# Eight modulation chunks moved into attention units, and weight splits placed ahead of the silu

## The chip, the core and the metric

One NeuronCore of a Trainium2 chip runs the whole kernel. Its engines work side by side and meet through semaphores: TensorE (PE, matmuls and transposes, with its weight loads shown as PEld), VectorE (DVE), ScalarE (ACT), GpSimd (POOL), and SyncE (SP), which here only issues DMAs. Time is that of the device in microseconds, the median of the runs.

## The reference, cut to what matters

Two transformer blocks follow one another on 256 tokens of width 1024, in float32. The first block is feed-forward, attention, feed-forward, and an embedding gate. The second has two layers; each takes its shifts, scales and gates from a modulation vector:

```python
swiglu(x, w_gu, w_down): g, u = split(x @ w_gu); return (silu(g) * u) @ w_down
# second block, layer = 0, 1; x is the 256 tokens, ctx 256 tokens of context
mod   = silu(c)     @ w_mod[layer] + b_mod[layer]      # 1024 x 6144, six parts of 1024
mod_c = silu(c_ctx) @ w_mod[layer] + b_mod[layer]
shift1, scale1, gate1, shift2, scale2, gate2 = split(mod, 6)
h = rms_norm(x, norm_mix) * (1 + scale1) + shift1
q, k, v, hy, g = split(h @ w_in[layer]);  attn = attention(q, k and v of ctx and x); hyo = hyena(hy)
x = x + gate1 * ((sigmoid(g_a) * (attn @ w_o_attn) + sigmoid(g_h) * (hyo @ w_o_hyena)) @ w_out)
x = x + gate2 * swiglu(rms_norm(x, norm_ffn) * (1 + scale2) + shift2, w_gate_up, w_down)
# layer 0 does the same for ctx; ctx attends to its own 256 keys only
```

## The kernel before

**Weights.** All weights stream through a ring of three slots, one chunk of 1 MB (128 x 2048) after the other in a fixed order over the whole kernel (`STAGES`, `FIRST`). SP loads a chunk with two DMAs of 512 KB into `RAW` when DVE has split the chunk three before it (`lo_done`). ACT rounds it to `WHI` (`split_w`, line 684), when PE has finished the chunk three before (`pe_done`); DVE writes the rest to `WLO` (line 1108). PE multiplies with both: activations are likewise two parts, and a product is three matmuls, or, in `by_pairs`, two (line 1769 with 512 columns, 1770 with 256).

**Order.** Each engine has its own program, written out by hand. `steps` runs a body over the chunks of a stage: body j handles the result of chunk j, and calls `split_w` for chunk j + `AHEAD` (2). Whatever an engine waits for holds up all that stands behind it in its program.

**Gate-and-up of the first block** (`ffn1_gu`, `ffn2_gu`, 22 chunks each, PE's `gate_up`). For chunk j, ACT copies half of the PSUM result to `GU` (line 768, `gu_lo`), DVE adds the other half (1279, `gu_sum`) and multiplies by the inverse root mean square (1281, `gu`), ACT applies silu to the gate (770, `sil`), and DVE multiplies gate and up to the hidden tile `HB1` (1284, `h`). PE waits for `gu_sum` of three chunks before, as a PSUM region comes round. In `silus1` (ACT) and `hidden1` (DVE) the split of chunk j + 2 stands first in the body, ahead of this sequence; for j = 0 the norm's root (`norm_std`) and its reciprocal (`norm_row`) follow the split. The squares of the norm are summed over tiles by three POOL additions (`add_squares`, line 616) and then by a matmul (`norm_sum_added`, 1905), which PE does after chunk 0 in ffn1 and after chunk 1 in ffn2. In ffn1, DVE's body 0 ends with `later_parameters` (copies of parameters, `EXT` for the bias table at line 1251); PE's `context`, eight transposes (1950) after chunk 1, waits for them, and chunk 2 waits for `EXT`. The last body starts with the split of the first hidden tiles (`first_hidden`), for which the down projection waits (`hs_lo`).

**Modulation.** `w_mod` is 1024 x 6144 for each of two layers, 48 chunks of 128 x 2048, numbered over layer, third (`r`) and row tile. A chunk is multiplied by a 128 x 32 tile of `SC`, in which two columns hold silu of c and c_ctx: four products of 512 columns, one for each quarter of the PSUM partitions, which the trace shows as eight matmuls of line 1869. All of them add up in one PSUM bank; the rows are copied out (`mod_rows`), transposed by PE (`mod_turn`, four transposes, 1847) and added to the bias by DVE (`mod_columns`, `mod_sums`). Chunks 0 to 39 (`MAIN`) are spread over the first block: ten in ffn1's gate-and-up, one after a weight chunk each (bodies 7 to 16), others around the attention, and 32 to 39, which are the second third of layer 1 (gate1 and shift2), in ffn2's gate-and-up (bodies 6 to 13). SP loads each with one DMA of 1 MB (`mod_load`). The last eight, 40 to 47, are done by `late_modulation` in bank 1 at the start of the second layer, with rows in `MROW2` and `late_columns` on DVE.

**Attention of the second block, first layer.** After the hyena convolution (`forward`, `spectra`, `inverse`, `convolved`) come 16 units: 0 to 7 are the heads of the tokens with 512 keys, 8 to 15 the heads of the context with 256 keys. PE's iteration u computes the scores of unit u + 1 (`scores2`, lines 2318 and 2320), the values of unit u - 1 (`values`, 2330, which waits for `PT`), and transposes the probabilities of unit u (2352). DVE takes the maxima (1533) and scales, ACT does the exponentials (999) and copies the transposed probabilities to `PT` (1020). Scores of even units lie in banks 0 and 1, of odd ones in 2 and 3; with 256 keys only 0 and 2 are used. Then come two chunks of the hyena output (`oh`), and `mix`, four groups of three chunks, into whose first and last group the second layer's filter network (`network`, `taps`) is put. SP's loads for the first group of mix are issued ahead of the attention, those of the second after it.

Of the kernel before, what the change touches and what calls it, by code (L numbers as in the profile page):

```python
# [34 lines left out]
P = 128  # L35
D = 1024
KT = D // P
TX = 256
# [134 lines left out]
HALVES = 0  # L173
# [54 lines left out]
def two_blocks_kernel(nc, d):  # L228

    with ExitStack() as ctx:  # L230
# [53 lines left out]
        MROW2 = at("MROW2", [P, 512], 142 * K)  # L284
        SQ1, SQ2 = at("SQ1", [P, KT, TX], A), at("SQ2", [P, KT, TB], A)
# [148 lines left out]
        def _(sp):  # L434
# [31 lines left out]

            def late_load(n):

                if n == 0:
                    sp.wait_ge(S("pe_done"), FIRST["dn0"])  # L470
                elif n == 1:
                    sp.wait_ge(S("hs_lo"), 3 * (FT // 2))
                elif n == 5:
                    sp.wait_ge(S("h"), 3 * FT)
                    sp.wait_ge(S("late"), 160)
                elif n == 6:
                    sp.wait_ge(S("pe_done"), FIRST["dn0"])
                src = d["w_mod_2"][1][P * n:P * n + P, 4096:6144]
                sp.dma_start(MLATE[n][:, :, :], src.rearrange("p (b n) -> p b n", b=4)).then_inc(S(f"mod_raw{n}"), 16)
# [80 lines left out]
            for layer in range(2):  # L560
# [21 lines left out]
                mix(None, 0)  # L582
                with sp.Fori(0, 3) as i:
                    mix(i, 1)
# [90 lines left out]
        def _(act):  # L675
# [82 lines left out]
            def silus1(stage, inst, pre):  # L758
                def body(i, j, c):
                    if i is None and j == FT - 1:  # L760
                        first_hidden(inst, HB1, SHI1, TX)
                    split_w(i, c + AHEAD)
                    if i is None and j == 0:
                        norm_std(pre, 2)
# [3 lines left out]
                    act.activation(GU[:, j % RING, :, :], ringw(j)[:, :, TX:TB], ACT.Copy).then_inc(S("gu_lo"), 1)  # L768
                    act.wait_ge(S("gu"), lin(i, 3, FT * inst + j + 1))
# [156 lines left out]
            for layer in range(2):  # L926
# [96 lines left out]

                act.wait_ge(S("b_o"), u0 + len(units))
# [77 lines left out]
        def _(dve):  # L1102
# [164 lines left out]
            for inst, (pre, post) in enumerate(((0, 1), (4, 5))):  # L1267
                f = f"ffn{inst + 1}"

                def hidden1(i, j, c):  # L1270
                    if i is None and j == FT - 1:
                        first_hidden(inst, HB1, SHI1, SLO1, TX)
                    if i is None and j == 0:
                        split_w(i, c + AHEAD)
                        norm_row(pre, 2)
                    else:
                        split_w(i, c + AHEAD)
                    dve.wait_ge(S("gu_lo"), lin(i, 3, FT * inst + j + 1))
                    dve.tensor_tensor(GU[:, j % RING, :, :], ringw(j)[:, :, 0:TX], GU[:, j % RING, :, :], ALU.add).then_inc(S("gu_sum"), 1)
                    dve.wait_ge(S("gu_sum"), lin(i, 3, FT * inst + j + 1))  # L1280
                    dve.tensor_tensor(GU[:, j % RING, :, :], GU[:, j % RING, :, :], over_tiles(RT[:, 0:TX], 2), ALU.mult)\  # L1281
                       .then_inc(S("gu"), 1)
                    dve.wait_ge(S("sil"), lin(i, 3, FT * inst + j + 1))
# [166 lines left out]
            for layer in range(2):  # L1450
# [3 lines left out]
                for q in range(6):  # L1454
                    split_w(None, FIRST[f"qkv{layer}"] + q + AHEAD)
                    if q in (1, 2) and layer == 1:

                        ctx_low(2, range(4 * q - 4, 4 * q))
                    if q == 3 and layer == 1:
                        late_columns(1, 2, 2)  # L1460
                        dve.wait_ge(S("mod_ev"), 12)
                        gain_columns(1, 1)
# [173 lines left out]
                def mix(i, m):  # L1636
# [25 lines left out]
                    if layer == 0 and m == 0:  # L1662
                        network(1, 2)
                mix(None, 0)
# [60 lines left out]
        def _(pe):  # L1725
# [71 lines left out]
            def taps(layer, t):  # L1797

                if t == 0:
                    pe.wait_ge(S("f_h"), 3 * layer + 3)  # L1800
                else:
# [48 lines left out]
            def late_modulation(*ns):  # L1850

                for n in ns:
# [7 lines left out]
                    last.then_inc(S("mod_used"), 1)  # L1860

# [310 lines left out]
            for layer in range(2):  # L2172
# [13 lines left out]
                for q in range(6):  # L2186
# [13 lines left out]
                    if q == 2 and layer == 1:  # L2200
                        mod_turn(2, 1, MROW2)
# [140 lines left out]
                for u, (grp, h) in enumerate(units):  # L2342
                    if u + 1 < len(units):
                        scores2(u + 1)
                    if u:
# [11 lines left out]
                for j in range(2):  # L2357
                    if j == 0:
                        pe.wait_ge(S("b_o"), u0 + len(units))
                    outs = [PS[:, 4 * j + t, 0:nt] for t in range(4)]  # L2360
# [3 lines left out]
                def mix(i, m):  # L2364
                    c = FIRST[f"mix{layer}"] + 3 * m
                    for g, (hi, lo) in enumerate(((AHI2, ALO2), (AHI2, ALO2), (A2HI, A2LO))):
# [12 lines left out]
                        if layer == 0 and m == 0:  # L2379
                            network(1, g)  # L2380
                        if layer == 0 and m == 3 and g < 2:
# [86 lines left out]
```

## Time and profile before

| | |
|---|---|
| Runs, us | 1938.47, 1939.00, 1944.54 (median 1939.0) |
| Profiled execution, us | 1944.93 |
| Its span, us | 1943.1 |
| Busy: PE, PEld, DVE, ACT, POOL | 1877.0 (97%), 1579.1 (81%), 1005.0 (52%), 799.7 (41%), 119.8 (6%) |
| Granted PE clock, mean | 0.985 |
| DMA | 287 MB, mean 148 GB/s |
| Modulation: loads, matmuls of line 1869 | 40 of 1024 KB, 320 |

Matmuls are pipelined and their ends are modelled, so 97% busy does not mean PE at its peak; start-to-start distances say more. A row of a timeline gives the start, the duration, the engine, the line, the operation with output and input tiles and shapes, how many, and in brackets the idle time before it and what ended that. A row of waits gives the total, the number and the longest, in us.

### The profile page before, as it was taken

To read this page: it belongs to the slowest core of one execution; us is meant where nothing else is said; L and a number is where in the kernel's file an instruction comes from. 1 tells how busy PE (TensorE), PEld (TensorE's weight loads), DVE (VectorE), ACT (ScalarE), POOL (GpSimd) and SP (SyncE) were. 2 spreads that over 40 slices of the span, in tenths; PEclk is the share of its full clock that TensorE was granted. 3 is DMA by queue.
4 is the path that set the end of the run, shared out by engine and by line. 5 is a ranking of instruction groups with operands and counts; after the bars stand their busy time and mean duration, and the time that the engine had idled before them with its cause. 6 is when DMAs were issued, how large, how long until landed. Compare 5 with 4: busy or idle time off the path is not lost.

```text
span 1943.1 us, 27515 instructions
## 1 busy us (share of the span) xinstructions
PE 1877.0 (97%) x11336; PEld 1579.1 (81%) x11336; DVE 1005.0 (52%) x1209; ACT 799.7 (41%) x999; POOL 119.8 (6%) x116
## 2 busy tenths in 40 slices
PE   6999998999999999999999999999999989999998
PEld 5779896777986888767888778888887968988898
DVE  5666475566756436764334422223236485565664
ACT  5445435444545424254323422222235435355543
POOL 3000111200004101000000100000001010000000
PEclk8999999999999899999999999999999999989999
DMA  8986487597542322002323233332355312556651
GB/s 245 325 258 247 130 281 261 176 322 202 209 167 73 125 87 87 22 1 87 105 86 114 80 101 101 89 106 89 126 218 190 126 54 72 189 137 188 184 188 62
DMA packets 289291, 287.00 MB, mean 148 GB/s; under 512 B 8699, under 2 KB 265362, under 8 KB 283051
## 3 DMA queue, kind: packets, MB, share of 16 engines
q1 hardware_dynamic: 286856, 279.88, 45.1%
q0 software_dynamic: 2112, 5.68, 1.0%
q8 instruction: 73, 1.20, 0.3%
q14 instruction: 23, 0.19, 0.0%
q10 hardware_dynamic: 227, 0.06, 0.0%
HBM read 283.07 MB, written 2.38 MB: 147 GB/s over the span
## 4 chain that ended last, share of the span: by engine, by line
PE 84%; DVE 5%; ACT 3%; POOL 3%; issue 2%; DMA 1%; SPq 0%; POOLq 0%; ACTq 0%; DVEq 0%
PE PS L1729 19%; PE PS L1731 19%; PE PS L1730 19%; PE PS L1769 11%; PE PS L1770 5%; PE PS L2330 1%; POOL SQ L616 1%; PE PS L1869 1%; POOL X L632 1%; PE PS L2292 1%; PE PS L2318 1%; ACT WHI L684 1%; ACT PB L999 1%; PE PS L1898 1%; DMA RAW<-in_w_in_dram 1%
## 5 line engine op out<-in xcount | busy, mean ns | idle before, releaser
L1108 DVE TENSOR_TENSOR WLO<-RAW,WHI 128x2048 fp32r<-128x2048 f32 x210 | 484.8, 2310 | 412.0 <-ACT WHI L684 411.9
L684 ACT ACTIVATE WHI<-RAW 128x2048 fp32r<-128x2048 f32 x210 | 400.5, 1908 | 253.8 <-PE PS L1731 226.1
L1729 PE MATMUL PS<-AHL,WHI 128*128 128x512 f32 (+1 forms) x1424 | 487.0, 342 | 2.3 <-DVE AHL L1215 2.0
L1730 PE MATMUL PS<-AHL,WHI 128*128 128x512 f32 (+1 forms) x1424 | 481.0, 338 | 0.0
L1731 PE MATMUL PS<-AHL,WLO 128*128 128x512 f32 (+1 forms) x1424 | 481.0, 338 | 0.0
L1769 PE MATMUL PS<-AHL,WHI 128*128 128x512 f32 x1056 | 381.7, 405 | 9.3 <-DVE AHL L1215 4.4
L1729 PEld LDWEIGHTS PS<-AHL,WHI 128*128 128x128 f32 x1424 | 270.0, 190 | 37.6 <-issue 7.0
L1770 PE MATMUL PS<-AHL,WLO 128*128 128x256 f32 x1056 | 297.9, 282 | 0.0
L1730 PEld LDWEIGHTS PS<-AHL,WHI 128*128 128x128 f32 x1424 | 270.1, 190 | 29.8 <-issue 1.4
L1731 PEld LDWEIGHTS PS<-AHL,WLO 128*128 128x128 f32 x1424 | 270.0, 190 | 29.1
L1769 PEld LDWEIGHTS PS<-AHL,WHI 128*128 128x128 f32 x1056 | 201.6, 191 | 76.8 <-issue 27.1
L1729 PE MATMUL PS<-SHI,WHI 128*128 128x256 f32 (+1 forms) x704 | 219.7, 312 | 0.8 <-DVE SLO L1114 0.8
L1731 PE MATMUL PS<-SHI,WLO 128*128 128x256 f32 (+1 forms) x704 | 217.9, 309 | 0.0
L1730 PE MATMUL PS<-SLO,WHI 128*128 128x256 f32 (+1 forms) x704 | 217.8, 309 | 0.0
L1770 PEld LDWEIGHTS PS<-AHL,WLO 128*128 128x128 f32 x1056 | 202.4, 192 | 0.0
L1729 PEld LDWEIGHTS PS<-SHI,WHI 128*128 128x128 f32 x704 | 134.2, 191 | 12.1 <-issue 4.8
L1731 PEld LDWEIGHTS PS<-SHI,WLO 128*128 128x128 f32 x704 | 134.3, 191 | 6.9
L1730 PEld LDWEIGHTS PS<-SLO,WHI 128*128 128x128 f32 x704 | 134.3, 191 | 6.8
L1081 ACT ACTIVATE SIL<-PS 128x512 f32<-128x512 f32 x22 | 13.2, 600 | 176.2 <-PE PS L1731 176.2
L1704 DVE TENSOR_TENSOR HB<-SIL,PS 128x512 f32 (+1 forms) x22 | 15.1, 686 | 134.1 <-ACT SIL L1081 134.1
L770 ACT ACTIVATE GU<-GU 128x256 f32<-128x256 f32 x44 | 18.4, 418 | 106.5 <-DVE GU L1281 106.5
L632 POOL TENSOR_TENSOR X<-X,TU 128x256 f32<-128x256 f32 x32 | 27.9, 908 | 456.0 <-DVE TU L1222 456.0
(279 smaller groups left out, 1915.8 us busy)
## 6 DMA issues: line engine op xcount, KB each, us to landing
RAW<-in_w_in_dram SPq DMA_DIRECT2D x98, 512.0 KB, 4.5
RAW<-in_ffn_w_gu_dram SPq DMA_DIRECT2D x88, 512.0 KB, 6.6
RAW<-in_w_gate_up_dram SPq DMA_DIRECT2D x88, 512.0 KB, 4.9
MRAW<-in_w_mod_dram SPq DMA_DIRECT2D x40, 1024.0 KB, 7.7
RAW<-in_ffn_w_down_dram SPq DMA_DIRECT2D x44, 512.0 KB, 4.2
RAW<-in_w_down_dram SPq DMA_DIRECT2D x44, 512.0 KB, 3.8
RAW<-in_w_out_dram SPq DMA_DIRECT2D x24, 512.0 KB, 4.6
RAW<-in_w_o_attn_dram SPq DMA_DIRECT2D x16, 512.0 KB, 4.0
```

The lines of the kernel that those rows point to most:

```text
L616: pool.tensor_tensor(SQ1[:, 0:w, :], SQ1[:, 0:w, :], SQ1[:, w:2 * w, :], ALU.add).then_inc(S("n_pre"), 1)
L632: pool.tensor_tensor(X[:, k, 0:TX], X[:, k, 0:TX], TU[:, k, :], ALU.add).then_inc(S("xu"), 1)
L684: act.activation(WHI[:, c % RING, :], RAW[:, c % RING, :], ACT.Copy).then_inc(S("hi_done"), 1)
L999: act.activation(PB[:, s, t, 0:n], src, ACT.Exp, scale=RC[:, col:col + 1], bias=NM[:, s, t:t + 1], accum_out=SMX[:, s, t:t + 1]).then_inc( ...
L1108: dve.tensor_tensor(WLO[:, c % RING, :], RAW[:, c % RING, :], WHI[:, c % RING, :].bitcast(F32), ALU.subtract)\
L1729: pe.matmul(out, whi, xhi, start=first, stop=False, skip_group_check=shared)
L1730: pe.matmul(out, whi, xlo, start=False, stop=False, skip_group_check=shared)
L1731: return pe.matmul(out, wlo, xhi, start=False, stop=last, skip_group_check=shared)
L1769: pe.matmul(out[:, b, :], whi, both[:, :, a, 0:TX], start=a == 0, stop=False, skip_group_check=True)
L1770: last = pe.matmul(out[:, b, 0:TX], wlo, both[:, 0, a, 0:TX], start=False, stop=a == KT - 1, skip_group_check=True)
L1869: last = pe.matmul(PS[32 * b:32 * b + 32, 7, :], SC[:, at:at + 32], MRAW[mod_slot(t)][:, b, :], start=t == 0, stop=t == MAIN - 1)
L1898: last = pe.matmul(PS[:, bank, 64 * g:64 * g + 64], IDENT[:, 32 * g:32 * g + 1].broadcast_to([P, P]), grouped_half(n_norm, v), start=True, ...
```

## The change

It does two things. First, `HALVES` goes from 0 to 16, so `MAIN` is 32: chunks 32 to 39 leave ffn2's gate-and-up (their matmuls and their loads), and are loaded as 16 halves of 256 columns per quarter (512 KB each) into five slots `MHALF`. PE multiplies two halves in each of the iterations u = 7 to 14 of the first layer's attention, after the scores of the next unit and ahead of the values, into bank 1. ACT copies the bank to `MROW1` after the last unit, ahead of its wait for the last output; PE waits for that copy ahead of the `oh` chunks, and transposes the rows after the third chunk of mix's first group; DVE adds the bias there. The filter taps wait for it. SP issues the halves between the loads of mix's first and second group. Second, in `silus1` and `hidden1` the splits go one chunk further ahead: chunk j + 3 is split in body j, on ACT between its copy and its silu, on DVE between its first multiply and its wait for silu; in body 0 the split of j + 2 stays first, and that of j + 3 stands ahead of the norm. The other turns of modulation rows are renumbered.

```diff
-HALVES = 0
+HALVES = 16
...
+        MHALF = [at(f"MHALF{n}", [P, 4, TX], off * K) for n, off in enumerate((168, 172, 192, 196, 140))]
+        MROW1 = at("MROW1", [P, 512], 200 * K)
...
+            def half_load(h):
+
+                if h == 0:
+                    sp.wait_ge(S("y_h"), 16)
+                    sp.wait_ge(S("y_mul"), 28)
+                elif h >= 5:
+                    sp.wait_ge(S("mod_used"), MAIN + h - 4)
+                k = h // 2
+                src = d["w_mod_2"][1][P * k:P * k + P, 2048:4096].rearrange("p (b n) -> p b n", b=4)[:, :, TX * (h % 2):TX * (h % 2) + TX]
+                sp.dma_start(MHALF[h % 5][:, :, :], src).then_inc(S(f"mod_raw{h % 5}"), 16)
...
                 mix(None, 0)
+                if layer == 0:
+                    for h in range(HALVES):
+                        half_load(h)
                 with sp.Fori(0, 3) as i:
...
@@ silus1 (ACT)
-                    split_w(i, c + AHEAD)
                     if i is None and j == 0:
-                        norm_std(pre, 2)
+                        split_w(i, c + AHEAD)
                     act.wait_ge(S("pe_done"), lin(i, 3, c + 1))
                     if inst or j >= RING:
                         act.wait_ge(S("h"), lin(i, 3, FT * inst + j - RING + 1))
                     act.activation(GU[:, j % RING, :, :], ringw(j)[:, :, TX:TB], ACT.Copy).then_inc(S("gu_lo"), 1)
+                    if i is not None or j < FT - 1:
+                        split_w(i, c + AHEAD + 1)
+                    if i is None and j == 0:
+                        norm_std(pre, 2)
                     act.wait_ge(S("gu"), lin(i, 3, FT * inst + j + 1))
...
+                if layer == 0:
+                    late_rows(MAIN + HALVES, MROW1)
                 act.wait_ge(S("b_o"), u0 + len(units))
...
@@ hidden1 (DVE)
                     if i is None and j == 0:
                         split_w(i, c + AHEAD)
-                        norm_row(pre, 2)
-                    else:
-                        split_w(i, c + AHEAD)
                     dve.wait_ge(S("gu_lo"), lin(i, 3, FT * inst + j + 1))
                     dve.tensor_tensor(GU[:, j % RING, :, :], ringw(j)[:, :, 0:TX], GU[:, j % RING, :, :], ALU.add).then_inc(S("gu_sum"), 1)
+                    if i is None and j == 0:
+                        split_w(i, c + AHEAD + 1)
+                        norm_row(pre, 2)
                     dve.wait_ge(S("gu_sum"), lin(i, 3, FT * inst + j + 1))
...
                        .then_inc(S("gu"), 1)
+                    if i is not None or 0 < j < FT - 1:
+                        split_w(i, c + AHEAD + 1)
                     dve.wait_ge(S("sil"), lin(i, 3, FT * inst + j + 1))
...
                     if layer == 0 and m == 0:
                         network(1, 2)
+                        late_columns(6, 2, 1)
...
@@ PE
                     pe.wait_ge(S("f_h"), 3 * layer + 3)
+                    if layer == 1:
+                        pe.wait_ge(S("mod_ev"), 10)
...
+            def half_modulation(h):
+
+                pe.wait_ge(S(f"mod_raw{h % 5}"), 16 * late_loads(h % 5, h + 1, 0))
+                at = 10 + 32 * (h // 2) - 8
+                cols = slice(TX * (h % 2), TX * (h % 2) + TX)
+                for b in range(4):
+                    last = pe.matmul(PS[32 * b:32 * b + 32, 1, cols], SC[:, at:at + 32], MHALF[h % 5][:, b, :],
+                                     start=h == 0, stop=h >= HALVES - 2, skip_group_check=True)
+                last.then_inc(S("mod_used"), 1)
...
                 for u, (grp, h) in enumerate(units):
+                    late = layer == 0 and NH2 - 1 <= u < 2 * NH2 - 1
                     if u + 1 < len(units):
                         scores2(u + 1)
+                    if late:
+                        half_modulation(2 * (u - NH2 + 1))
+                        half_modulation(2 * (u - NH2 + 1) + 1)
                     if u:
                         values(u - 1)
...
                         pe.wait_ge(S("b_o"), u0 + len(units))
+                        if layer == 0:
+                            pe.wait_ge(S("mod_row"), 2)
...
                             network(1, g)
+                            if g == 2:
+                                mod_turn(2, 6, MROW1)
```

## Rows read from the trace of the kernel before

**Rows 1.** The page: the chain that ended last, by engine.

```profile
PE 84%; DVE 5%; ACT 3%; POOL 3%; issue 2%; DMA 1%; SPq 0%; POOLq 0%; ACTq 0%; DVEq 0%
```

**Rows 2.** Waits of the PE from 360 to 512 us, the second gate-and-up.

```profile
PE PS L1769 <- DVE WLO L1108: 2.8, 1, 2.8
PE PS L1729 <- DVE SLO L1114: 0.8, 1, 0.8
```

**Rows 3.** Timeline of ACT in the second gate-and-up.

```profile
388.54 0.42 ACT L770 ACTIVATE GU<-GU 128x256 f32<-128x256 f32 x1 [3.20 <-DVE GU L1281]
388.87 1.90 ACT L684 ACTIVATE WHI<-RAW 128x2048 fp32r<-128x2048 f32 x1
...
470.95 0.60 ACT L768 ACTIVATE GU<-PS 128x512 f32<-128x512 f32 x1 [1.15 <-PE PS L1770]
482.04 0.60 ACT L768 ACTIVATE GU<-PS 128x512 f32<-128x512 f32 x1 [0.42 <-PE PS L1770]
```

**Rows 4.** Timeline of DVE over the same turn.

```profile
387.10 0.68 DVE L1279 TENSOR_TENSOR GU<-PS,GU 128x512 f32<-128x512 f32 x1
387.82 0.69 DVE L1281 TENSOR_TENSOR GU<-GU,RT 128x512 f32<-128x512 f32 x1
390.80 2.29 DVE L1108 TENSOR_TENSOR WLO<-RAW,WHI 128x2048 fp32r<-128x2048 f32 x1 [1.38 <-ACT WHI L684]
```

**Rows 5.** Three stretches: us; busy PE, PEld, DVE, ACT, POOL; clock, DMA share, GB/s.

```profile
387.33:410.94 23.61, 23.44 (x132) 19.60 (x136) 16.01 (x17) 10.82 (x12) 0.00 (x0) 1.00 0.93 280
410.94:459.53 48.59, 48.59 (x290) 35.36 (x289) 32.29 (x33) 22.36 (x24) 0.00 (x0) 1.00 0.97 297
459.53:504.93 45.40, 44.59 (x258) 38.76 (x257) 30.55 (x33) 21.49 (x25) 0.00 (x0) 1.00 0.65 198
```

**Rows 6.** The PE's chain: one modulation chunk among fp32 work, and six in a row.

```profile
331.22 1.00 PE PS L1869 x8
...
1471.64 5.29 PE PS L1858 x48
```

**Rows 7.** Timeline of POOL: the sums of squares of two norms.

```profile
23.23 2.65 POOL L616 TENSOR_TENSOR SQ<-SQ 128x256 f32<-128x256 f32 x1
...
374.09 3.21 POOL L616 TENSOR_TENSOR SQ<-SQ 128x512 f32<-128x512 f32 x1
377.38 0.72 POOL L616 TENSOR_TENSOR SQ<-SQ 128x256 f32<-128x256 f32 x1
```

**Rows 8.** Timeline of DVE beside the second of them.

```profile
373.37 2.80 DVE L1108 TENSOR_TENSOR WLO<-RAW,WHI 128x2048 fp32r<-128x2048 f32 x1 [3.21 <-ACT WHI L684]
```

**Rows 9.** Timelines of ACT and DVE at the kernel's start.

```profile
25.30 1.91 ACT L684 ACTIVATE WHI<-RAW 128x2048 fp32r<-128x2048 f32 x1 [2.76 <-DMA RAW<-in_ffn_w_gu_dram]
...
34.34 0.54 DVE L1251 TENSOR_TENSOR EXT<-PS,MASK 16x384 f32<-16x384 f32 x1
```

**Rows 10.** Timeline of PE at the start: the transposes after the second chunk.

```profile
36.94 1.04 PE L1950 MATMUL PS<-IDENT,CS 128*128 128x128 f32 x8
```

**Rows 11.** Waits of the PE from 851 to 878 us, the units of 256 keys.

```profile
PE PS L2330 <- ACT PT L1020: 4.4, 8, 1.3
```

**Rows 12.** Timelines of PE and DVE in unit 14.

```profile
872.77 1.03 PE L2320 MATMUL PS<-QKV 128*128 128x256 f32 x4
874.25 1.13 PE L2330 MATMUL PS<-PT,VT 128*128 128x256 f32 x4 [0.45 <-ACT PT L1020]
...
874.47 0.68 DVE L1533 TENSOR_REDUCE NM<-PS 128x2 f32<-128x512 f32 x1
```

**Rows 13.** Timeline of PE: the four transposes of modulation rows.

```profile
516.51 0.60 PE L1847 MATMUL PS<-IDENT,MROW 128*128 128x128 f32 x4
516.87 0.36 PE L1729 MATMUL PS<-SHI,WHI 128*128 128x256 f32 x1
```

**Rows 14.** A stretch of weight loads of 512 KB, columns as in the stretches above.

```profile
1450.00:1452.00 2.00, 2.00 (x11) 1.65 (x10) 0.00 (x0) 0.00 (x0) 0.00 (x0) 1.00 1.10 347
```

**Rows 15.** The page: issues of 512 KB, last number us to landing.

```profile
RAW<-in_w_in_dram SPq DMA_DIRECT2D x98, 512.0 KB, 4.5
```

More of the change, by code:

```diff
@@ L1459, in _ @@
                     if q == 3 and layer == 1:
-                        late_columns(1, 2, 2)
+                        late_columns(1, 3, 2)
                         dve.wait_ge(S("mod_ev"), 12)
@@ L2200, in _ @@
                     if q == 2 and layer == 1:
-                        mod_turn(2, 1, MROW2)
+                        mod_turn(3, 1, MROW2)
                 tq = nt // P
```

## The prediction

> **What bounds the kernel now.** I read the page's chain first, then the waits of TensorE (PE), then the timelines of ScalarE (ACT) and VectorE (DVE) in the two places that the diff touches. The chain is PE for 84% of the span [rows 1], so a microsecond counts where PE works or waits for work. The page's busy time cannot separate these; the cadence of chunks can.
>
> In the second gate-and-up (ffn2, the part of it that the change empties) three regimes follow one another [rows 5]. From 387.33 to 410.94 us four chunks take 23.61 us, 5.90 each. From 410.94 to 459.53 there are eight modulation chunks and seven weight chunks. From 459.53 to PE's end at 504.12 (504.93 less the wait of 0.8 [rows 2]) eight weight chunks take 44.6 us, 5.57 each; two turns of ACT's copies, each released by PE, say 5.55 [rows 3]. So PE alone needs 5.57, and 5.90 has another owner. The reader sees it in the timelines: silu 0.42, then the split of ACT 1.90 [rows 3], the split of DVE 2.29, its add 0.68 and its multiply 0.69 [rows 4], and then silu again: 5.98 in a ring, with small overlaps 5.9. ACT may not split before silu, silu waits for DVE's multiply, and DVE's multiply stands behind its own split. With modulation between, PE needs more than 5.9 and the ring hides; without it the ring would be the bound.
>
> **The change part by part.** (a) *Modulation out of ffn2's gate-and-up.* The middle stretch is 48.59 us; less seven chunks of 5.57 that is 9.6 us for eight, 1.2 each. Six in a row cost 0.88 each, one between fp32 work 1.00 [rows 6]; the rest is the way in and out.
>
> (b) *Splits ahead of silu.* After it, ACT copies (0.60), splits (1.90), then does silu (0.42): 2.9 us of its own. DVE adds, multiplies, waits for ACT's split, splits, multiplies: from PE's end of a chunk 0.6 + 1.9 + 2.3 + 0.4 = 5.2 us, and the next turn no longer waits for the last of these. Both are under 5.57, so the 19 chunks from the fourth on run at PE's rate: 19 x 5.57 = 105.8 us.
>
> Where does the fourth chunk start? Before, it waited 2.8 us for its split [rows 2], which stood behind the norm; that wait goes. But something new stands in its place. The split of the fourth chunk now reaches DVE at about 376.9 (copy at 373.9, split of the third chunk to 376.17 [rows 8], add 0.7). POOL is then in the last two of the three additions whose sum the third chunk waits behind: 374.09 to 377.30, then 0.72 [rows 7]. The row shows what happens when the two meet: POOL's 512-column addition took 3.21 us beside DVE's split, more than its 1024-column one, and the same small addition took 2.65 at 23.23, where a DVE split ran, against 0.72 alone [rows 7]. So DVE starts at 377.3 and ends at 379.6, POOL's last addition ends near 380.2 instead of 378.1: PE is 2.0 us later. If DVE's add before it blocked POOL too, it would be 2.7; no row shows that add beside POOL, and I take 2.0, since only the split is seen to block.
>
> That an addition of two SBUF inputs on DVE and a POOL instruction that reads SBUF exclude one another for a whole instruction is what the Trainium skill states in SBUF — State Buffer, Who interferes with whom; by it DVE's add, which reads one input from PSUM, costs POOL nothing: the sum would be the one below with 2.0, and 0.7 us less of a gain without that rule. The slowed additions agree with it on the split; no run here shows the add.
>
> Fourth chunk: 387.33 - 2.8 + 2.0 = 386.5. End of gate-and-up: 386.5 + 105.8 = 492.3. The first hidden tiles are then later than PE: copy 0.6, add and multiply 1.4, DVE's split behind ACT's to 4.8, the hidden product 5.25, half of them split 5.85 after the 21st chunk, against 5.57: 0.4 us of wait. Down projection starts at 492.7, before at 504.93: **-12.2 us**.
>
> (c) *The same reordering in the first gate-and-up.* Modulation stays there and PE sets the pace; nothing is gained. Its end gets the same 0.4 us wait, which it has not now: **+0.4**. At the start ACT now splits the fourth chunk ahead of the first norm. The third landed at 25.3 [rows 9]; at the 280 to 297 GB/s of such stretches [rows 5] the fourth's 1.05 MB lands at 28.9, its splits end at 30.8 and 33.1, and what DVE does after the norm comes 3.0 us later: EXT ends at 37.9 instead of 34.9 [rows 9]. PE needs the parameters at 36.94 and EXT at about 37.9, after the transposes [rows 10]. It just fits; **+0.3**, between 0 and 1.5.
>
> (d) *Sixteen halves in the units.* Each unit from 7 to 14 gets 16 matmuls of 256 columns, as many columns as one chunk, so a block costs between 0.88 and 1.24; I take 1.1, nearer to the row among fp32 work [rows 6]. The cover is PE's waits for ACT's copy of the transposed probabilities: 4.4 us in eight waits, of which the longest, 1.3, lies behind the last block [rows 11]. That leaves 3.1, and 0.45 of it belongs to the eighth block, which stands behind the last scores and hides in that long wait. Seven blocks move the scores: 7 x 1.1 = 7.7 less 2.65. DVE reads the scores 0.67 us after they end (872.77 + 1.03 to 874.47 [rows 12]), slack once: 4.4 remain: **+4.4**, from 2.8 (at 0.88) to 5.4 (at 1.24). Units that took 2.88 now take about 3.5, and PE sets them.
>
> Their loads: DMA stood still there. Five halves load while units 0 to 6 run; each later one is issued when the half five before is used, 2.5 units or 9 us ahead. A 512 KB load lands in 4.5 us [rows 15], and a stretch of them moves 347 GB/s [rows 14], 1.5 us a half, 3.0 a unit against 3.5. Hidden, and if the cover goes, see the rivals. SP, where the halves stand between the weight loads of mix's first and second group, issues nothing else in this time. ACT's copy of the rows runs while PE and DVE finish the last unit.
>
> (e) *Four transposes in mix.* 0.36 us between starts [rows 13], on PE's path: **+0.4**. The two small column sums on DVE, and the two removed later, lie beside PE: 0. The wait of the filter taps on them comes three groups later: 0.
>
> Sum: -12.2 + 0.4 + 0.3 + 4.4 + 0.4 = **-6.7 us**. The profiled execution took 1944.9 us (span 1943.1), the median of three runs is 1939.0 and one of them was 1944.5, so the difference, not the level, carries over: **1932.3 us**. With the bounds of (c), (d) and of POOL's delay, 1930.5 to 1934.5.
>
> **The rivals.**
> *No collision on POOL* (DVE's split waits or POOL is through by then): 2.0 us more gained, 1930.3. Against it stand the two slowed additions.
> *A half costs as much as a chunk,* since each has its own eight matmuls and weight loads: 1.9 a block instead of 1.1. Seven blocks 5.6 more and the eighth shows 0.7: +6.3, 1938.6. For it: nothing in the trace has this form; against it: six chunks in a row take exactly what their columns take.
> *The reordering does not open the ring* (ACT or DVE still paces the chunks, by a wait I took to be free): 19 x 5.90 = 112.1, 6.3 more, 1938.6. For it: DVE's own turn is 5.2 of 5.57, thin.
> *The other side: the halves' transfers run one after another.* Eleven must come between the first use and the last, some 26 us. Above 2.4 us each they are late, and each 0.1 more costs 1.1 us; the kernel gets slower from 3.0 us. At the 4.5 of a single landing it is 11 x 4.5 - 26 = 23 us later, 1955. Against it: 512 KB in 4.5 us would be 117 GB/s, and 347 is three of them at once [rows 14, 15].
> The Trainium skill (DMA: Bandwidth & Descriptors, Bandwidth) has a rule that speaks against halves: batch DMAs to 1 MiB or more for 75% of peak. By the fit on that page (Anatomy of one DMA, made for the software path), 2.0 us plus bytes over 436 GB/s, a half takes an estimated 3.2 us alone, and in series the time would come out near 1941; no row here shows 512 KB loads in series.
>
> **How the numbers follow.** Forecast 0.58, no collision 0.12, dear halves 0.12, ring stays 0.12, late halves 0.06. A measurement of this kernel can tell about 0.3%, 5.8 us. The forecast of 6.7 lies just beyond that: of its 0.58 I put 0.41 beyond and 0.17 within. Faster 0.41 + 0.12 = 0.53, same 0.17 + 0.12 + 0.12 = 0.41, slower 0.06. The range takes in both cases near 1938.6 and stops at 1929.0 below, short of no collision with cheap blocks: 1929.0 to 1939.0.
>
> **What would show each step.** ACT's copies in ffn2's gate-and-up released by PE every 5.55 us and no wait for WLO; POOL's last addition there near 2.7 us instead of 0.72; units of 256 keys at 3.5 us with no wait for ACT's copy; no wait for the halves' DMAs. I am wrong if units run at 4 or more, if the fourth chunk still waits, or if DVE becomes the releaser at the start.

## The result, and the profile after

The changed kernel took 1937.8 us (median of 20 runs, 1933.4 to 1940.5) beside 1940.7 us of the kernel before on the same chip: ratio 0.9981, 95% interval 0.9974 to 0.9987, or -3.7 us where -6.7 was forecast (the two medians alone differ by 2.9). A second group of runs of the same two kernels gave 0.9984 (0.9975 to 0.9994). By the bound of 0.3% that is no change; the sign is certain, the size is about half of the forecast. The profiled execution took 1936.3 us (span 1934.5), 8.7 us less than the profiled one of before; that one was 4 to 6 us above the medians of its kernel, so the two spans must not be subtracted. By the page's chain PE is 88% of it, answering to [rows 1]:

```profile
PE 88%; DVE 4%; POOL 2%; ACT 2%; issue 1%; DMA 1%; SPq 0%; ACTq 0%; POOLq 0%; DVEq 0%
```

I read PE's waits first, in the second gate-and-up (answers to [rows 2]), then from 22 to 60 us and from 843 to 878 us (answers to [rows 11]):

```profile
PE PS L1941 <- POOL SQ L632: 3.4, 1, 3.4
PE PS L1753 <- DVE SLO L1135: 0.3, 1, 0.3
...
PE PS L1941 <- POOL SQ L632: 1.3, 1, 1.3
PE PS L1986 <- DVE PAR L1267: 1.0, 1, 1.0
PE PS L1986 <- DVE X L1285: 0.5, 1, 0.5
...
PE PS L2366 <- ACT PT L1039: 1.4, 2, 0.7
```

The wait of 2.8 us for the fourth chunk's split is gone. The wait for POOL's sum is 3.4 us; the kernel before has this row in the same place:

```profile
PE PS L1905 <- POOL SQ L616: 1.3, 1, 1.3
```

At the start PE waits for the parameters, which it did not. In the units 1.4 us of waiting for ACT's copy are left of 4.4.

POOL and DVE from 373 to 382 us, answering to [rows 7, 8]:

```profile
373.67 8.42 POOL L632 TENSOR_TENSOR SQ<-SQ 128x1024 f32<-128x1024 f32 x3 [2.52 <-ACT SQ L772]
...
376.14 3.21 POOL L632 TENSOR_TENSOR SQ<-SQ 128x512 f32<-128x512 f32 x1
...
379.44 2.65 POOL L632 TENSOR_TENSOR SQ<-SQ 128x256 f32<-128x256 f32 x1
...
375.43 2.79 DVE L1129 TENSOR_TENSOR WLO<-RAW,WHI 128x2048 fp32r<-128x2048 f32 x1 [3.22 <-ACT WHI L700]
378.14 0.68 DVE L1297 TENSOR_TENSOR GU<-PS,GU 128x512 f32<-128x512 f32 x1
378.74 2.77 DVE L1129 TENSOR_TENSOR WLO<-RAW,WHI 128x2048 fp32r<-128x2048 f32 x1
```

The first of these rows stands for all three additions. They take 8.42 us where they took 6.50 in the kernel before:

```profile
371.61 6.50 POOL L616 TENSOR_TENSOR SQ<-SQ 128x1024 f32<-128x1024 f32 x3 [2.52 <-ACT SQ L756]
```

That is the collision, at 1.92 us against the 2.0 forecast. And behind PE's longer wait stands something that the forecast did not have. PE's timeline, then the windows of the same stretches (columns as in [rows 5]):

```profile
382.14 0.70 PE L1941 MATMUL PS<-SQ,ONES 128*128 128x256 f32 x2 [3.36 <-POOL SQ L632]
...
383.16 0.63 PE L1793 MATMUL PS<-AHL,WHI 128*128 128x512 f32 x1
...
383.80 0.63 PE L1793 MATMUL PS<-AHL,WHI 128*128 128x512 f32 x1
...
386.32 0.39 PE L1793 MATMUL PS<-AHL,WHI 128*128 128x512 f32 x1
...
386.67 0.40 PE L1793 MATMUL PS<-AHL,WHI 128*128 128x512 f32 x1
```

```profile
382.49:386.32 3.83, 3.83 (x14) 3.24 (x13) 2.45 (x2) 2.18 (x4) 0.00 (x0) 0.55 1.19 290
386.32:497.46 111.14, 111.10 (x630) 96.15 (x628) 80.98 (x82) 55.10 (x62) 0.00 (x0) 1.00 0.65 189
```

PE came back at the lower of its two clock levels, 1.2 GHz: the granted clock is 0.50 from 383 to 386 us, 0.55 over the row above. Six pairs of matmuls start 0.64 us apart instead of 0.35, which loses 1.7 us. From the fourth chunk on ACT's copies, each released by PE, stand 5.65 us apart:

```profile
424.05 0.60 ACT L783 ACTIVATE GU<-PS 128x512 f32<-128x512 f32 x1 [2.95 <-PE PS L1794]
429.70 0.60 ACT L783 ACTIVATE GU<-PS 128x512 f32<-128x512 f32 x1 [2.95 <-PE PS L1794]
```

In the units a block takes what it was said to take, and the loads hide (a unit of PE's timeline, and the landing times of the halves, least, median, longest):

```profile
857.40 1.03 PE L2356 MATMUL PS<-QKV 128*128 128x256 f32 x4
858.36 1.07 PE L1894 MATMUL PS<-MHALF,SC 128*32 128x256 f32 x16
859.36 1.13 PE L2366 MATMUL PS<-PT,VT 128*128 128x256 f32 x4
...
860.77 1.03 PE L2356 MATMUL PS<-QKV 128*128 128x256 f32 x4
```

```profile
DMA to landing us min/median/max: 3.7/4.8/8.7
```

**Where the time went, stage by stage.** Equal instructions of two traces can be set side by side; each number is how much a kernel gained (-) or lost on the profiled execution of before, between landmarks that stand there at 175 (behind the end of the first gate-and-up), 376 (PE's last pairs ahead of the norm's sum in the second), 520 (behind its end), 850 and 885 (the units of 256 keys), 950 (mix) and 1914 us, close to the end. The last column is the difference by the runs: (ratio - 1) x 1941 us, with its 95% interval. The kernels are those of the next section.

| | to 175 | to 376 | **to 520** | to 850 | **to 885** | to 950 | to 1914 | by the runs |
|---|---|---|---|---|---|---|---|---|
| changed | 1.0 | 1.0 | -9.3 | -2.1 | 3.9 | 0.4 | -3.6 | -3.7 (-5.0, -2.5) |
| changed, again | 1.9 | 1.0 | -9.3 | -2.3 | 3.9 | 0.4 | -3.7 | -3.1 (-4.9, -1.2) |
| before, again | 0.9 | -0.5 | 0.7 | -2.1 | 0.0 | 0.0 | -4.8 | -1.0 (-2.7, 0.8) |
| halves only | 0.1 | 0.8 | -1.9 | -1.6 | 3.9 | 0.4 | -5.0 | 2.3 (0.6, 4.1) |
| splits only | 2.1 | -0.4 | -0.8 | -1.6 | 0.0 | 0.0 | -1.6 | -0.8 (-2.5, 1.0) |
| old order in the first | -0.4 | 0.0 | -8.3 | -1.8 | 3.9 | 0.4 | -2.8 | -6.6 (-9.1, -4.1) |
| split waits | 1.5 | -0.2 | -12.7 | -3.4 | 3.9 | 0.4 | -2.7 | -9.1 (-11.5, -6.6) |
| DVE adds | 1.7 | 1.1 | -16.4 | -1.9 | 3.9 | 0.4 | -2.7 | -13.4 (-16.1, -10.7) |
| DVE adds, old first | 1.1 | -0.2 | -16.4 | 0.0 | 3.9 | 0.4 | -2.7 | -13.4 (-15.9, -10.9) |
| DVE adds, old start | 1.5 | -0.7 | -16.5 | -2.1 | 3.9 | 0.4 | -5.1 | -13.6 (-16.1, -11.1) |
| sum later | 4.4 | 1.1 | -16.3 | -3.7 | 4.0 | 0.4 | -1.4 | -8.7 (-11.3, -6.0) |
| fewer products | 3.7 | -0.5 | -16.4 | 0.0 | 3.8 | 0.4 | -3.0 | -9.5 (-11.8, -7.2) |
| fewer columns | 3.9 | -0.4 | -16.3 | -2.3 | 0.3 | 0.4 | -3.7 | -14.4 (-16.9, -11.8) |

The row of the kernel before, measured again, says how to read the others: to 850 and to 1914 it too is 2.1 and 4.8 us "faster", where nothing was changed, so those columns are chance of the one execution, while the units and mix repeat within 0.2 us. The column to 376 is chance too: it is 1.0 in both executions of the changed kernel and -0.2 where the split waits, with the same code up to there. The changed kernel itself is -9.3 + 3.9 + 0.4, and 1.0 to 2.0 in the first gate-and-up (0.5 to 1.5 at its start, 0.5 at its end, below): -4.0 to -3.0 us, and the runs say -3.7 and -3.1.

### The profile page after: what moved, and what is told of

Same layout as the page of the kernel before. It is cut to its first block, busy times and chain, and to the rows that moved or that the text cites. A ratio compares the mean times of both kernels' runs of the same rounds, so it can differ in the third digit from the quotient of the medians.

```text
span 1934.5 us, 27669 instructions
## 1 busy us (share of the span) xinstructions
PE 1875.3 (97%) x11404; PEld 1582.2 (82%) x11404; DVE 1004.5 (52%) x1209; ACT 797.0 (41%) x1000; POOL 121.3 (6%) x116
## 4 chain that ended last, share of the span: by engine, by line
PE 88%; DVE 4%; POOL 2%; ACT 2%; issue 1%; DMA 1%; SPq 0%; ACTq 0%; POOLq 0%; DVEq 0%
PE PS L1753 20%; PE PS L1755 19%; PE PS L1754 19%; PE PS L1793 12%; PE PS L1794 6%; PE PS L2366 2%; PE PS L1905 1%; POOL X L648 1%; PE PS L2328 1%; PE PS L2354 1%; POOL SQ L632 1%; DVE WLO L1129 1%; PE PS L2392 1%; PE PS L1920 1%; PE PS L2180 1%
## 5 line engine op out<-in xcount | busy, mean ns | idle before, releaser
L1793 PEld LDWEIGHTS PS<-AHL,WHI 128*128 128x128 f32 x1056 | 201.9, 191 | 65.2 <-issue 16.3
L783 ACT ACTIVATE GU<-PS 128x512 f32<-128x512 f32 x44 | 26.2, 597 | 125.7 <-PE PS L1794 125.7
L1297 DVE TENSOR_TENSOR GU<-PS,GU 128x512 f32<-128x512 f32 x44 | 30.4, 691 | 55.1 <-ACT GU L783 55.0
```

The source lines that it names most:

```text
L1793: pe.matmul(out[:, b, :], whi, both[:, :, a, 0:TX], start=a == 0, stop=False, skip_group_check=True)
```

## The experiments

**Halves only.** The splits go back to their old place:

```diff
@@ silus1
+                    split_w(i, c + AHEAD)
                     act.wait_ge(S("pe_done"), lin(i, 3, c + 1))
...
-                    if i is not None or j < FT - 1:
-                        split_w(i, c + AHEAD + 1)
@@ hidden1: likewise
```

> The eight chunks stand in the attention units as in the changed kernel; the splits keep their old place ahead of the copies. Theory (the ring of silu, splits and multiply sets 5.90 us a chunk unless the splits move): the modulation that leaves takes 9.6 us away, 15 chunks of the second gate-and-up go from 5.57 to 5.90, +5.0, the halves cost +4.0: -0.6 us against the kernel before, within 1.5 of it, and ScalarE's copies there stand 5.9 us apart. Rival (the order of the splits is worth nothing, PE paces either way): -9.6 + 4.0 = -5.6 us, copies 5.57 to 5.65 us apart.

Measured +2.3 us (0.6 to 4.1), 2.9 above the expected -0.6 where 1.5 was allowed; the rival is 8 us away. ACT's copies stand 5.90 to 6.00 us apart, 5.93 in the mean, so the theory that the ring sets 5.90 us holds. The stage came out 2.7 us dearer than expected (-1.9 for -4.6), and 2.3 of that are PE's wait for the hidden tiles, 3.1 where it was 0.8, from its waits of 355 to 510 us:

```profile
PE PS L1786 <- DVE WLO L1126: 3.5, 4, 2.9
PE PS L1746 <- DVE SLO L1132: 3.1, 1, 3.1
```

In the last body ACT and DVE, now themselves late, split the hidden tiles ahead of the last result. Moving the halves alone made the kernel slower; the two parts of the change belong together.

**Splits only.** The kernel before with the new order of splits and `HALVES = 0`.

> The modulation stays where it was before the change; only the splits move ahead of the silu. Theory (DVE's split of the fourth chunk holds up POOL's three additions, PE waits 3.4 instead of 1.3 us for them and comes back at the lower clock): in the second gate-and-up -2.8 (fourth chunk's wait) -1.0 (four chunks at 5.65 instead of 5.90) +2.0 (POOL) +1.7 (six pairs of matmuls at 0.64 instead of 0.353 us), at the start and end of the first +1.0: about +0.9 us against the kernel before, between 0 and +2. Rival (no collision that costs PE anything): -2.8 -1.0 +1.0 = -2.8 us, and POOL's additions end as early as in the kernel before.

Measured -0.8 us (-2.5 to 1.0), between the two: the expected +0.9 is just inside the interval, the rival's -2.8 just outside. The trace decides, with POOL's additions at 8.43 us and PE waiting 3.4 for them, as the theory has it:

```profile
373.36 8.43 POOL L616 TENSOR_TENSOR SQ<-SQ 128x1024 f32<-128x1024 f32 x3 [2.52 <-ACT SQ L756]
...
PE PS L1910 <- POOL SQ L616: 3.4, 1, 3.4
```

**Old order in the first gate-and-up.** The new order only `if inst`; where `inst` is 0, the splits, the root and its reciprocal stand where they stood before:

```diff
-                    if i is not None or j < FT - 1:
+                    if inst and (i is not None or j < FT - 1):
                         split_w(i, c + AHEAD + 1)
... (hidden1 likewise, and the old place for inst 0 in both)
```

> The changed kernel, with the old order of splits in the first gate-and-up alone. Theory (the new order gains nothing there and costs 1.0 us at the start, where DVE's parameters come later): 1.0 us faster than the changed kernel, about -4.6 against the kernel before, and the down projection of the first block starts where it did before. Rival (the 1.0 us is chance of one profile): the same as the changed kernel, -3.6.

Measured -6.6 us (-9.1 to -4.1), 3 us less than the changed kernel; the expected -4.6 is inside the interval, the rival's -3.6 just outside. The stage gives 1.4 to 2.3 of the 3 (-0.4 against 1.0 and 1.9). The two edits below that touch the start did not repeat the gain by the runs.

**DVE adds.** POOL's `add_squares(2, 4)` is gone; in `hidden1`:

```diff
+                    if inst == 1 and i is None and j == 0:
+                        dve.wait_ge(S("n_sq"), KT * (pre + 1))
+                        for r, w in enumerate((4, 2, 1)):
+                            if r:
+                                dve.wait_ge(S("n_pre"), 6 + r)
+                            dve.tensor_tensor(SQ1[:, 0:w, :], SQ1[:, 0:w, :], SQ1[:, w:2 * w, :], ALU.add).then_inc(S("n_pre"), 1)
```

> The changed kernel, with the three additions of squares of the second gate-and-up's norm done by DVE ahead of its split of the third chunk, instead of by POOL beside DVE's splits. Theory (POOL held up by DVE's splits is what PE waits for, and PE's low clock follows from that wait): PE's wait of 3.4 us ahead of the sum's matmul goes, and with it the six slow pairs, 1.7: about 5 us faster than the changed kernel, -8.7 against the kernel before, between -7 and -10. Rival 1 (the clock falls there anyway): 3.4 us faster, -7.0. Rival 2 (DVE is now late with its splits of the third or fourth chunk, a new wait of 2 us or more on WLO): at most 2 us faster, -5.6 or worse.

Measured -13.4 us (-16.1 to -10.7), 9.8 less than the changed kernel, twice the expected 5. DVE's and PE's timelines:

```profile
374.36 2.41 DVE L1296 TENSOR_TENSOR SQ<-SQ 128x1024 f32<-128x1024 f32 x3 [1.41 <-ACT SQ L771]
376.69 2.28 DVE L1128 TENSOR_TENSOR WLO<-RAW,WHI 128x2048 fp32r<-128x2048 f32 x1
378.89 0.68 DVE L1302 TENSOR_TENSOR GU<-PS,GU 128x512 f32<-128x512 f32 x1
379.49 2.28 DVE L1128 TENSOR_TENSOR WLO<-RAW,WHI 128x2048 fp32r<-128x2048 f32 x1
...
379.47 0.59 PE L1946 MATMUL PS<-SQ,ONES 128*128 128x256 f32 x2
```

The same three additions take 2.41 us on DVE, in a gap where it was idle, and its splits 2.28 instead of 2.79: the collision had cost both sides. PE takes the sum without a wait and stays at clock 1.00. The stage is 7.1 us shorter than in the changed kernel. 5.1 of that are what the theory named; 2.0 are the pace: copies 5.55 us apart, 19 times 0.10 less. The other 2.7 of the 9.8 us stand in no stage that the edit touches, and the interval is as wide.

```profile
424.56 0.60 ACT L782 ACTIVATE GU<-PS 128x512 f32<-128x512 f32 x1 [2.84 <-PE PS L1799]
430.11 0.60 ACT L782 ACTIVATE GU<-PS 128x512 f32<-128x512 f32 x1 [2.84 <-PE PS L1799]
```

**The changed kernel again.**

> The changed kernel once more, unchanged, beside the others of this group. Theory (its place depends on the kernel alone, and the profile's 5.65 us a chunk in the second gate-and-up is chance of one execution): -3.6 to -5 us against the kernel before, and its pairs of matmuls in the two gate-and-up stages at 0.347 or 0.353 us without a rule. Rival (0.353 belongs to the change): 0.353 in the second gate-and-up again.

Measured -3.1 us (-4.9 to -1.2); pairs at 0.353 us in the second gate-and-up again and at 0.347 in the last gate-and-up of the kernel, so the rival is not excluded (see the last section).

**DVE adds, old order in the first:** the two edits together.

> DVE does the additions of the second gate-and-up's norm, and the first gate-and-up keeps the old order of splits. Theory (two separate costs of the changed kernel, 5.1 and 1.5 us): 1.5 us faster than the version with the additions alone, 6.6 faster than the changed kernel, about -14 us against the kernel before by the last group's runs, -11 by the changed kernel's first. Rival (the start costs nothing): as the additions alone.

Measured -13.4 us (-15.9 to -10.9), the same as the additions alone. An interval of 2.5 us either way cannot show 1.5; no gain was seen.

**Sum later.** PE takes the norm's sum after the third chunk, and the fifth is split ahead of the norm:

```diff
-                    if j == inst and i is None:
+                    if j == 2 * inst and i is None:
                         norm_sum_added(2 * inst, pre)
... (silus1 and hidden1: split_w(i, c + AHEAD + 2) in body 0 if inst, none in body 1)
```

> The changed kernel, POOL still adds the squares beside DVE's splits; but PE takes the sum after the third chunk instead of the second, and the fifth chunk is split ahead of the norm too. Theory (what cost was PE's wait and the low clock behind it, not POOL's slowness): POOL's three additions still take 8.4 us, PE does not wait for them and has no slow pairs, and the kernel is 4 to 5 us faster than the changed one. Rival (the norm is now so late that the fifth or sixth chunk waits for its split or for the addition of three chunks before): a new wait of 2 us or more, and at most 2 us faster.

The additions on POOL are as slow as ever:

```profile
377.09 8.46 POOL L632 TENSOR_TENSOR SQ<-SQ 128x1024 f32<-128x1024 f32 x3 [2.52 <-ACT SQ L772]
```

PE doesn't wait for them or for a split of weights, and the stage is as short as with DVE's additions, -16.3. So in this stage PE's wait and what follows it is the cost, not POOL's slowness. By the runs it is -8.7 us (-11.3 to -6.0), 5 us less than the changed kernel and 4.7 more than DVE's additions. Its trace has 2.7 us of those 4.7 at the start, in code that is the same in both; the rest stays open.

**Fewer products.** DVE adds; the middle twelve halves do one of four products (three quarters of those rows are left out):

```diff
-                for b in range(4):
+                for b in range(4 if h < 2 or h >= HALVES - 2 else 1):
```

> The version with DVE's additions; of the sixteen halves the middle twelve do one of their four products, so six blocks have 4 matmuls instead of 16, and three quarters of these rows of the modulation are left out. Theory (PE sets the units of 256 keys only by what a block exceeds PE's wait of 0.4 to 0.5 us for the copied probabilities): a block of 1.1 us becomes 0.3 and hides, the units go back from 3.36 to 2.9 us, and of the 3.9 us that the halves cost in the trace 3.0 come back: 3 us faster than the version with all products. Rival (the place costs by its loads or its waits, not by its columns): no more than 1 us faster.

The theory fell: the stretch of the units costs 3.8 us as with all products. The block, from PE's timeline:

```profile
857.87 1.05 PE L1899 MATMUL PS<-MHALF,SC 128*32 128x256 f32 x4
```

Four matmuls take 1.05 us where sixteen took 1.07. The four products of a half have 32 stationary columns each and write four bands of 32 PSUM rows; they run side by side, so leaving out three frees nothing. That array tiles of 128 x 32, four of them, work independently and in parallel is what the Trainium skill states in TensorEngine Tiling (Array Packing), Tiling Modes; the trace agrees, at very nearly the full factor of four. By the runs it is -9.5 us (-11.8 to -7.2), again with a start 2.0 us later in its trace than with all products.

**Fewer columns.** DVE adds; the middle halves do all four products on 32 of 256 columns (seven eighths are left out):

```diff
-                cols = slice(TX * (h % 2), TX * (h % 2) + TX)
+                w = TX if h < 2 or h >= HALVES - 2 else 32
+                cols = slice(TX * (h % 2), TX * (h % 2) + w)
```

> The version with DVE's additions; the middle twelve halves do all four products, but on 32 of their 256 columns, so seven eighths of their columns of the modulation are left out. The run with fewer products showed a block of the same 1.0 us with a quarter of its matmuls. Theory (the four products of a half go to four bands of 32 rows and run side by side, so a block costs what its columns cost, and PE sets the units of 256 keys): a block of some 0.15 us, hidden in PE's wait of 0.45; six units at 2.88 instead of 3.36 us; 2.9 us less in the stretch of the units than with all columns, -16 us against the kernel before. Rival (loads, waits or the place set the units): 3.36 us a unit again, -13.

The units are back at 2.88 us and the stretch costs 0.3 instead of 3.9 us, more than the 2.9 expected back:

```profile
853.13 0.33 PE L1900 MATMUL PS<-MHALF,SC 128*32 128x32 f32 x16
853.65 1.13 PE L2372 MATMUL PS<-PT,VT 128*128 128x256 f32 x4 [0.18 <-ACT PT L1038]
```

With the same sixteen instructions, loads and place, columns alone make the cost: the forecast's term (d) is shown. By the runs it is -14.4 us (-16.9 to -11.8), which takes in both the expected -16 and the rival's -13: the trace tells them apart, the runs do not. The start is 2.2 us later in the trace than with DVE's additions.

**Split waits.** The changed kernel and one wait more:

```diff
                     if i is None and j == 0:
+                        if inst:
+                            dve.wait_ge(S("n_pre"), 9)
                         split_w(i, c + AHEAD + 1)
                         norm_row(pre, 2)
```

> The changed kernel with one wait more and nothing else: in the second gate-and-up DVE holds back its split of the fourth chunk until POOL's three additions are done. Theory (that split and POOL's additions keep each other up): the additions take 6.5 us again instead of 8.4, PE waits 1.3 to 1.5 us for them instead of 3.4 and has no slow pairs behind that; the fourth chunk's split ends 2.3 us after POOL, well ahead of PE: 3.6 us faster than the changed kernel, about -7.5 against the kernel before. Rival (the additions are slow for another reason, or the held split is late): no faster than the changed kernel, -3.6, or slower.

Measured -9.1 us (-11.5 to -6.6): a wait added on an engine makes the kernel 5.4 us faster, more than the 3.6 expected and within the interval. POOL, DVE and PE's wait:

```profile
372.89 6.50 POOL L632 TENSOR_TENSOR SQ<-SQ 128x1024 f32<-128x1024 f32 x3 [2.52 <-ACT SQ L772]
...
379.42 2.29 DVE L1129 TENSOR_TENSOR WLO<-RAW,WHI 128x2048 fp32r<-128x2048 f32 x1 [1.38 <-POOL SQ L632]
```

```profile
PE PS L1943 <- POOL SQ L632: 1.3, 1, 1.3
```

The additions take 6.50 again, PE waits 1.3, and its clock is 1.00 from 379 to 385 us. The stage gained 3.4 us, with the same 5.65 us a chunk as in the changed kernel. That is the collision (1.9) and the clock (1.7), alone.

**Old start.** DVE adds; in the first gate-and-up the fourth chunk's split stands behind the norm and the parameters' copies, the later ones stay one ahead.

> The version with DVE's additions; in the first gate-and-up the fourth chunk is split behind the norm and the copies of parameters, as before the change, and all later chunks one ahead, as in the changed kernel. Theory (the 1.5 us of the first gate-and-up are 1.0 at the start, where DVE's copies came later, and 0.5 at its end, where the hidden tiles come late): the start goes back to where it was, the end keeps its wait of 0.5 for SLO: 1.0 us faster than the additions alone, -14.4. Rival (the start differs by chance of the clock alone): -13.4, and PE's wait for parameters stays 1.0 us.

Measured -13.6 us (-16.1 to -11.1), against -13.4 and the expected -14.4 not to be told apart. In the trace PE's wait for `PAR` (3.1 with DVE's additions) is gone and the result of the fourth chunk is copied at 50.2 us instead of 51.1. Over all fourteen traces that copy starts at 50.05 us in the mean of the six with the old start (49.3 to 50.7) and at 51.5 in that of the eight with the new one (50.5 to 53.1): 1.5 us. Three of the eight, 52.4 to 53.1, make most of that; the two of the changed kernel are at 50.5 and 50.6, 0.5 behind the old start. The end keeps its 0.5.

**The kernel before again.**

> The kernel before, unchanged, as one more of the group: what no change looks like, in the ratio and stage by stage in the trace. Both theories: a ratio of 1.000 within 0.001, and differences between the two profiles of the same kernel in steps of 1 to 2 us where PE runs at its lower clock, and by the pairs of matmuls at 0.347 or 0.353 us.

Ratio 0.9995 (0.9986 to 1.0004). Its span is 4.8 us shorter than the first one of the same kernel (1938.3 for 1943.1), and 5.7 us were gained at the table's last landmark.

## Why the prediction was half right

**(a), (b): -12.2 us forecast, -9.3 measured twice.** Right: the modulation's time leaves, the ring of 5.90 us was real (halves only) and opens (no wait for `WLO`, copies released by PE), the fourth chunk's wait goes, POOL's additions are held 1.9 us longer, the end waits 0.3 for the hidden tiles. The step that failed is "Fourth chunk: 387.33 - 2.8 + 2.0 = 386.5". PE's timeline, less the 2.1 us by which the stage begins later, puts it at 387.8, 1.3 later. A wait lengthened from 1.3 to 3.4 us was costed as 2.0 of standing still, but PE came back at the lower clock and lost another 1.5 from start to start (1.7 in its six slow pairs, less 0.2 that its first pair after the wait lost in the kernel before as well). Against it 0.2 was gained, as the wait of 2.8 us that went was 3.0 from start to start. The other 1.6 us are the term "19 x 5.57 = 105.8", which was 19 x 5.65 = 107.4 in both traces. 1.3 + 1.6 = 2.9 closes the gap of the term.

**(c), the start: "It just fits; **+0.3**, between 0 and 1.5".** It did not fit. The copies came earlier than forecast (`EXT` ends at 37.3 instead of 37.9), but PE stands at the transposes before that, for `PAR`: 1.0 and 2.5 us in the two traces of the changed kernel, 3.1 with DVE's additions, 2.6 with the split waiting. So DVE became the releaser at the start, one of the prediction's own signs of being wrong. The loss is 0.5 in the changed kernel's own two traces and 1.5, the upper bound, over all eight with that start; the runs with DVE's additions show none, so its size stays open. My row for PE's need at 36.94 [rows 10] came from an execution in which PE ran at the lower clock before it and so was late itself: in the second execution of the same kernel the first of these transposes starts at 33.41. The end is 0.5, forecast 0.4.

**(d): +4.4 forecast, +3.9 measured;** block 1.0 between starts, taken as 1.1; units 3.36, said 3.5; PE sets them, columns price them, loads hide (from 813 to 818 us they moved 330 GB/s). **(e)** 0.4, as forecast.

Together: -9.3 + 0.5 + 1.5 + 3.9 + 0.4 = -3.0 us instead of -6.7, or -4.0 with the start at 0.5. Of the rivals, dear halves fell by the block of 1.07 us, the closed ring by the copies at 5.65, serial transfers by loads that overlap (a median of 4.8 us to landing, at a rate of 1.6 us a half, and no wait for one), and that without a collision by POOL's 8.42 us. The outcome was none of them but the forecast's own mechanism, with a cost behind the longer wait left out, the pace of a chunk too fast and the start taken as free. That the measured 1937.8 lies inside 1929.0 to 1939.0 is luck: it is beyond the bounds of the forecast itself, 1930.5 to 1934.5, and the range was drawn up to 1939.0 for two rivals near 1938.6 that did not happen. What (b) left open is answered too: POOL's 512-column addition ends 1.1 us after DVE's split both where DVE's add follows the split and in [rows 7, 8] where none does, so that add, with one input from PSUM, costs POOL nothing, as the Trainium skill has it in SBUF — State Buffer, Who interferes with whom.

The better version is the change with DVE's additions: 1928.4 us, 0.9931 (0.9917 to 0.9945) of the kernel before. What the change was worth without its collision is thus about 13 us, the faster pace of the pairs included.

## What to carry to other kernels

Ahead of moving work on one engine, look at what the others do in the same microseconds with the same memory: here a split placed 8 us earlier met three small additions of another engine and made the busiest engine wait, and the cure was to give the additions to the engine that had the gap, or just to hold the split back. Price a wait of TensorE with what can follow it: its length, and some pairs at nearly half the rate. And measure the kernel before twice in profile: a stretch that nothing touched differed by 4.8 us between two executions, more than the whole effect.

## What was not expected of the hardware

- *The clock after a wait.* Behind 3.4 us of waiting PE ran at a granted clock of 0.50 from 383 to 386. In the first execution of before it stayed at 1.00 behind a wait of 2.8, and in its second, behind one of 2.9, the window from 387 to 394 us shows 0.76. So behind nearly the same wait the loss was nothing in one execution and 1.6 us in the other (four pairs at 0.64, one at 0.78), and the mean has to be priced. At the start it nearly makes up for itself: in the first execution of before PE was slow from 30 to 36 us (0.65), reached the parameters late and did not wait; in the second it was at 1.00, waited 1.8 us for `X`, and ran at 0.72 from 44 to 48.
- *Two paces of one form.* In `by_pairs`, matmuls of 512 and 256 columns in turn, a pair takes 0.347 or 0.353 us over a whole stage, with a granted clock of 1.00 in both; matmuls of 256 columns alone take 0.120 everywhere. In the second gate-and-up it was 0.353 in the four traces with the new order, a wait for POOL and no modulation (with the old order, halves only, it changed within the stage), and 0.347 in all six where PE took the sum without a wait; with modulation in the stage it ended at 0.347 (before, splits only) or 0.353 (before again). In the last gate-and-up, which no edit touched, it changes from trace to trace. That the wait decides it fits the first and is not shown; it is worth 2.0 us here, and of the surplus of DVE's additions over what was expected, 4.7 us, it is the part that the trace names.
- *Four products for one.* Four products with 32 stationary columns each, into four bands of PSUM rows, take 1.07 us for two halves together, and one of the four takes 1.05.

Open is also why sum later and the two runs with fewer products or columns start 2 to 3 us later in their traces than DVE's additions, with the same code there. The granted clock from 36 to 40 us is 0.52, 0.78 and 0.50 in these three and 1.00 with DVE's additions, but 0.57 where the split waits, whose start is not late, so the clock alone does not explain it.
